# Moving weight slabs of the last layer between its stages: gate products into the scan groups, scan output products into the drain

## The chip, the cores and the metric

The kernel runs on the 8 cores of one Trainium2 chip. Four cores share one request of 256 tokens; every core works out most of the network for all 256 tokens of its request and, towards the end, only its own 64. The metric is the device time of the slowest core in microseconds. Before the change it was 1348.36 us, the median of three runs (1346.96 to 1348.69).

A core has a matrix engine (TensorE; PE in the rows, and PEld for its loading of weights), VectorE (DVE), ScalarE (ACT), GpSimd (POOL) and SyncE (SP), and transfer engines that bring data from the device's memory (DMA). The engines run their own instruction streams in order and wait for each other through semaphores.

## The reference, cut to what matters

Two layers, each a feed-forward block, a mixing block and another feed-forward block, then a last normalisation. The change is in the mixing block of the second layer:

```python
u = _rms_norm(x, mix_norm[i])
proj = u @ w_in[i]
p_glu, p_z, p_xbc, p_dt, p_gate = jnp.split(proj, splits, axis=-1)
y_a = _conformer_branch(p_glu, ...)   # a * sigmoid(gate), depthwise convolution of 31 taps, layer norm, silu, @ conf_w_out
y_b = _ssd_branch(p_z, p_xbc, p_dt, ...)   # convolution of 5 taps, scan in both directions over 8 groups, gated norm, @ ssd_w_out
g_a, g_b = jnp.split(jax.nn.sigmoid(p_gate + gate_bias[i]), 2, axis=-1)
x = x + (g_a * y_a + g_b * y_b) @ w_o[i]
x = x + 0.5 * _swiglu(_rms_norm(x, ffn2_norm[i]), ffn2_w_up[i], ffn2_w_down[i])
```

A scan position needs every token before it (or behind it, in the other direction), but its output is needed only for the core's own tokens in this last layer.

## The kernel before

**Weights.** They come in slabs of 128 x 1024 numbers, 512 KB. In the last layer's mixing block and all behind it a slab is used once, in the order of the list that `slab_order` builds. SyncE has one load per slab in its stream, in that order; each waits until TensorE has finished the slab that held the same slot before (`tail_free`). There are 16 slots in `wtail`, and 3 in `far_slots`, 1 in `front_slot` and 6 in `late_slots` join on the way: 26. So a slab's load can be issued when TensorE has finished the one 26 places ahead of it.

**Stages of the last layer's mixing block and behind** (178 slabs):

- *narrow*: 40 slabs (`TAIL[0:5]`: C, conv_gate, conv_a and twice z), products for the core's own tokens; `steps` count these slabs. ScalarE and VectorE work out dt beside them (`dt_steps`), and the rows for the scan go out to memory and back through `own_image`.
- *groups* 0 to 7: 3 slabs each, B and the two halves of x of one scan group, for all 256 tokens (line 1977, 128x128 weights, 256 columns). The function `group(L, g, ...)` of each engine has eight steps t and works on three groups at once: the slabs of group g, the scan of group g - 1, the norm of group g - 2. TensorE's order in a group is: slab B (t 0), scores (2000), transposes of x (2008), first x slab (t 1), group sum (2016), segment sums (1911, 1916), own x picked out by a product with a 0/1 matrix `sel` (2029), second x slab (t 2), y of the scan (1938, t 4).
- *drain*: `group` for g = 8 and 9, which have no slabs of their own. In its steps lie the 16 slabs of the gates: gate_b, eight, then gate_a, eight.
- *scan* (16 slabs of ssd_w_out), *conf* (8), *out* (8), then the second feed-forward block: *up* (40), *half_up* (4), *down* (22).

Slabs of narrow, the gates, and all from scan on have the core's own 64 tokens as TensorE's weights and 512 columns of the slab as moving data (line 2070, two products per slab). When such a stage is complete, ScalarE copies its bank out (`evacuate`, 1091), TensorE turns it by four transposes (`turn`, 2094), and ScalarE or VectorE uses it (`use`): for the gates, eight Tanh on ScalarE (1122).

**Chain through one group.** TensorE's group sum gives ScalarE the mean square (`group_root`, with a table load of its own, 761); ScalarE then copies out x (1052, 1054) and applies Exp to the four segment banks (`decays`, 975); VectorE adds the two directions (1509), multiplies by the scores (1520); TensorE makes y (1938); VectorE gates it (1530, 1533). Between these VectorE runs the convolution of 5 taps (1499, four operations for each of B and the two x) and the conformer's convolution of 31 taps: per unit of 128 channels two taps on ScalarE (`unit_ends`), 29 on VectorE (`unit_tap`, 1482), handed out over the steps by the table `TAPS_AT_OWN`. The transposes of x (2008) wait for the Silu of x (937), which waits for its convolution.

**Banks.** The four segment sums use banks 2, 3, 5 and 7, x's transposes and the own x bank 6, the gates banks 0 and 1, which the groups' slabs use as well.

## Time and profile before

| | us |
|---|---|
| time, median of 3 runs | 1348.36 |
| the profiled execution's own time | 1348.41 |
| its span on the slowest core (core 4) | 1345.7 |
| narrow stage, start to the groups' first slab | 1011.8 to 1074.2 |
| groups 2 to 6, from transposes to transposes | 14.5 each |
| start of up to the last slab of down | 1250.0 to 1339.1 |
| TensorE busy, whole span | 1272.9 (95%) |
| VectorE busy, whole span | 913.0 (68%) |
| transfers, whole span | 201 GB/s read from memory |

All times of a row are counted from the start of the span. TensorE's busy time counts an instruction until its result is out, so that it reads high; PEld shows better when the engine takes up work. A matrix product in 32-bit numbers leaves two records, so a slab of 128x128 weights is 16 records (x16) and a slab of own tokens 4 (x4). A row of waits names what ended the wait.

### The profile page before, as it was taken

The page shows a single profiled execution, that of the slowest core. Times are in us where ns is not written, and L with a number is a line of the kernel's source. Part 1 is how long each engine was busy: PE and PEld are TensorE (multiplying, and loading weights), DVE is VectorE, ACT ScalarE, POOL GpSimd, SP SyncE. Part 2 cuts the span into 40 slices and gives each one's busy share as a digit, 9 for nine tenths or more (in the row PEclk, how much of TensorE's full clock was granted, in tenths as well). Part 3 has the DMA queues.
Part 4 walks back from the last instruction along what each step waited for, and adds up shares of the span by engine and source line. Part 5 has one row for each costly group of instructions (what it writes and reads, how often), then busy time and mean ns, then how long its engine had stood idle before and what let it go on. Part 6 is the DMA issues. An engine that isn't in the chain of part 4 may idle for free.

```text
span 1345.7 us, 23989 instructions; the slowest of 8 cores (1338.9 to 1345.7 us)
## 1 busy us (share of the span) xinstructions
PE 1272.9 (95%) x9344; PEld 1105.2 (82%) x9344; DVE 913.0 (68%) x1819; ACT 689.8 (51%) x1193; POOL 53.4 (4%) x103
## 2 busy tenths in 40 slices
PE   5999999899999999999999999999999999999975
PEld 5999998899888899989999999999982388853321
DVE  5656578899999998767657576666686078971010
ACT  6534357577766775646434456444451256653201
POOL 1011500200000000000000000000000100000000
PEclk9999999899999999999999999999998999989999
DMA  8788754354444446555656556656579994459997
GB/s 261 207 261 237 214 174 151 126 182 140 137 150 175 140 140 205 172 160 169 188 177 182 173 180 209 200 164 197 151 221 321 329 334 127 122 171 331 332 336 252
DMA packets 78592, 272.43 MB, mean 202 GB/s; under 512 B 10432, under 2 KB 12032, under 8 KB 78480
## 3 DMA queue, kind: packets, MB, share of 16 engines
q1 hardware_dynamic: 71968, 257.20, 60.2%
q0 software_dynamic: 4784, 12.66, 3.0%
q8 instruction: 74, 1.21, 0.4%
q10 hardware_dynamic: 1728, 1.06, 0.3%
q14 instruction: 38, 0.31, 0.1%
HBM read 263.99 MB, written 6.88 MB: 201 GB/s over the span
## 4 chain that ended last, share of the span: by engine, by line
PE 46%; DVE 11%; DMA 6%; ACT 5%; issue 3%; ACTq 0%; SPq 0%; DVEq 0%
PE bank L1798 33%; PE bank L2070 7%; PE bank L1977 3%; DMA late_slots<-in_slabs 3%; DVE bc L1499 3%; DMA wtail<-in_slabs 3%; DVE wlo L1272 2%; DVE cacc L1482 2%; ACT whi L770 1%; PE bank L2076 1%; ACT L761 1%; DVE M L1520 1%; PE bank L2094 0%; PE bank L2008 0%; DVE acc L1283 0%
## 5 line engine op out<-in xcount | busy, mean ns | idle before, releaser
L1272 DVE TENSOR_TENSOR wlo<-wraw,whi 128x1024 fp32r<-128x1024 f32 x297 | 362.4, 1220 | 52.6 <-ACT whi L770 52.5
L1798 PE MATMUL bank<-uhi,whi 128*128 128x256 f32 x1280 | 372.5, 291 | 20.5 <-DVE ulo L1339 13.9
L770 ACT ACTIVATE whi<-wraw 128x1024 fp32r<-128x1024 f32 x297 | 312.0, 1051 | 115.6 <-PE bank L1798 108.7
L1798 PE MATMUL bank<-ulo,whi 128*128 128x256 f32 x1280 | 364.8, 285 | 0.0
L1798 PE MATMUL bank<-uhi,wlo 128*128 128x256 f32 x1280 | 364.5, 285 | 0.0
L1798 PE MATMUL bank<-hhi,whi 128*128 128x256 f32 x1008 | 286.9, 285 | 3.5 <-DVE hlo L1365 1.8
L1798 PE MATMUL bank<-hlo,whi 128*128 128x256 f32 x1008 | 285.2, 283 | 0.0
L1798 PE MATMUL bank<-hhi,wlo 128*128 128x256 f32 x1008 | 285.2, 283 | 0.0
L1798 PEld LDWEIGHTS bank<-uhi,whi 128*128 128x128 f32 x1280 | 248.1, 194 | 26.4 <-DVE ulo L1339 13.9
L1798 PEld LDWEIGHTS bank<-ulo,whi 128*128 128x128 f32 x1280 | 248.4, 194 | 1.0
L1798 PEld LDWEIGHTS bank<-uhi,wlo 128*128 128x128 f32 x1280 | 248.2, 194 | 0.0
L1798 PEld LDWEIGHTS bank<-hhi,whi 128*128 128x128 f32 x1008 | 193.4, 192 | 5.1 <-DVE hlo L1365 2.2
L1798 PEld LDWEIGHTS bank<-hlo,whi 128*128 128x128 f32 x1008 | 193.4, 192 | 0.1
L1798 PEld LDWEIGHTS bank<-hhi,wlo 128*128 128x128 f32 x1008 | 193.4, 192 | 0.0
L1482 DVE SCALAR_TENSOR_TENSOR cacc<-vp,prm,cacc 128x256 f32<-128x256 f32 (+1 forms) x464 | 148.7, 379 | 0.0
L1499 DVE SCALAR_TENSOR_TENSOR bc<-xpad,prm,bc 128x256 f32<-128x256 f32 x224 | 107.9, 481 | 22.3 <-ACT xpad L1054 18.8
L1373 DVE TENSOR_TENSOR fa<-bank,rbc 128x256 f32<-128x256 f32 x66 | 28.0, 425 | 69.2 <-PE bank L1798 59.9
L1379 DVE TENSOR_TENSOR fb<-bank,rbc 128x256 f32<-128x256 f32 x66 | 28.0, 424 | 61.0 <-PE bank L1798 61.0
L855 ACT ACTIVATE fa<-fa 128x256 f32<-128x256 f32 x66 | 27.7, 419 | 68.9 <-DVE fa L1373 68.8
L858 ACT ACTIVATE uhi<-fb 128x256 fp32r<-128x256 f32 x44 | 18.4, 417 | 80.6 <-DVE fb L1382 80.6
L1977 PE MATMUL bank<-cv,wtail 128*128 128x256 f32 x256 | 58.0, 382 | 0.0
L1807 PE MATMUL bank<-mix,wraw 128*128 128x256 f32 x256 | 58.0, 379 | 0.0
(333 smaller groups left out, 1423.0 us busy)
## 6 DMA issues: line engine op xcount, KB each, us to landing
wraw<-in_slabs SPq DMA_DIRECT2D x292, 512.0 KB, 4.5
wtail<-in_slabs SPq DMA_DIRECT2D x120, 512.0 KB, 9.8
late_slots<-in_slabs SPq DMA_DIRECT2D x30, 512.0 KB, 16.9
far_slots<-in_slabs SPq DMA_DIRECT2D x21, 512.0 KB, 15.6
wraw<-in_slabs SPq DMA_DIRECT2D x24, 384.0 KB, 3.3
all_image<-cv POOLq DMA_DIRECT2D x7, 512.0 KB, 5.7
front_slot<-in_slabs SPq DMA_DIRECT2D x7, 512.0 KB, 16.4
seg<-all_image POOLq DMA_DIRECT2D x8, 384.0 KB, 3.5
```

Source lines behind the costliest of these rows:

```text
L770: a_.activation(whi[:, t % RING, :], wraw[:, t % RAWS, :], ACT.Copy).then_inc(hi_ready, 1)
L855: a_.activation(fa[:, j, w], fa[:, j, w], ACT.Silu).then_inc(silu_ready, 1)
L858: a_.activation(h[0][:, i, w], fb[:, j, w], ACT.Copy).then_inc(hhi_ready, 1)
L1272: v_.tensor_tensor(wlo[:, t % RING, :], wraw[:, t % RAWS, :], f32(whi[:, t % RING, :]), ALU.subtract).then_inc(lo_ready, 1)
L1373: v_.tensor_tensor(fa[:, j, w], bank[2 * j][:, w], rbc[:, w], ALU.mult).then_inc(fa_ready, 1)
L1379: v_.tensor_tensor(fb[:, j, w], bank[2 * j + 1][:, w], rbc[:, w], ALU.mult).then_inc(ab_free, 1)
L1482: v_.scalar_tensor_tensor(out=dst, in0=src, scalar=prm2[:, L, by:by + 1], in1=dst, op0=ALU.mult, op1=ALU.add).then_inc(unit_tap_done, 1)
L1499: v_.scalar_tensor_tensor(out=dst, in0=src, scalar=prm2[:, L, at:at + 1], in1=dst, op0=ALU.mult, op1=ALU.add).then_inc(cv_ready if k == TA ...
L1798: ins = t_.matmul(out[:, 0:w.stop - w.start], a[:, slot, cols], b[:, at + k, w], start=start and k == 0 and a is whi and b is hi, stop=sto ...
L1807: ins = t_.matmul(out[:, w], wraw[:, s % RAWS, chunk(k)], normed(0)[:, k, w], start=k == 0, stop=k == nk - 1)
L1977: ins = t_.matmul(bank[conv_bank(G, j)][:, 0:T], weights_of(at)[:, chunk(k)], normed(L)[:, k, :], start=k == 0, stop=k == KD - 1)
L2070: ins = t_.matmul(bank[bank_at(i)][b * OWN:(b + 1) * OWN, 0:columns], tail_operand(what, k), weights_of(s)[:, at:at + columns], start=k == ...
```

## The change

- **Order of slabs.** In `slab_order` and on TensorE the gate slabs move from the drain into groups 0 to 7, two in each, at t = 3 and t = 6; a group reads 5 slabs. The drain's steps take the 16 scan slabs.
- **Gates.** Both accumulate in bank 7. gate_b is copied out, turned and put through its Tanh in group 4 (t = 0, 1 and 2 on ScalarE, TensorE, ScalarE), gate_a in group 8. Its first slab (group 4, t = 3) waits for the use of gate_b, since they share the bank (`sum_free(before(i))`).
- **Segment banks** are 2, 3, 5 and 6; scan, conf, out and up take banks 0, 1, 5, 7 in turn.
- **Own x.** The product with `sel` goes, with `sel` itself. At t = 0 of a group VectorE picks the own 64 columns of each half of x by four multiply-adds with `mine`, a 0/1 row of the core's place among its four (`choose_x`), as soon as x is through its Silu.
- **Conformer's convolution.** Units 0 and 1 are worked out in the narrow stage (58 taps of VectorE, two of ScalarE for each unit; the two for unit 2 as well), units 2 to 7 in the groups, 12 taps at t = 0 and 10 at t = 1; none are left in the drain.
- **Masks.** The four products that put -1e9 on forbidden places had the 128x128 identity as weights and the mask as moving data; now 64 rows of the transposed mask are the weights and 64 rows of the identity, repeated, the moving data.
- **Layer norm of the conformer.** Its mean is summed after the fourth scan slab in bank 7 and its squares after the ninth, in the same bank; its root shares a table load with the last group's.

```diff
@@ slab_order
-        if what == "gate_b" and m == 0:
+        if what == "gate_b":
             for g in range(NG):
                 for col in (C_B + g * P, C_X + g * 2 * P, C_X + (2 * g + 1) * P):
                     stationary("w_in", L, 0, KD, col)
+                for at in (2 * g, 2 * g + 1):
+                    order.append([("w_in", L, at % KD, (C_GB, C_GA)[at // KD] + t * P, P) for t in EVEN_ODD])
...
-        TAPS_AT_OWN = [(14, 11, 0, 0, 0, 0, 0, 0)] * (NG - 1) + [(15, 12, 1, 1, 0, 0, 0, 0), (15, 9, 1, 1, 2, 0, 0, 0)]
+        TAPS_AT_OWN = [(12, 10, 0, 0, 0, 0, 0, 0)] * NG + [(0,) * 8] * 2
+        NARROW_UNITS = 2
...
-        SEG_OWN = ((2, 3), (5, 7))
+        
+        def seg_own(c, d):
+
+            return bank[(2, 3, 5, 6)[2 * c + d]][:, 0:HPG * OWN]
...
-            return (1, 0, 1, 0, 1)[i] if i < I_GATE else (0, 1, 0, 1)[i - I_GATE] if i < I_OUT else (4, 5, 0, 1)[(i - I_OUT) % 4]
+            return (1, 0, 1, 0, 1)[i] if i < I_GATE else 7 if i < I_SCAN else (0, 1, 5, 7)[(i - I_SCAN) % 4]
@@ ScalarE
+            def tail_in_group(g, t):
+
+                if g < NG and t in (3, 6):
+                    at = 2 * g + t // 6
+                    tail_step(I_GATE + at // KD, at % KD)
+                if g in (NG // 2, NG) and t == 0:
+                    evacuate(I_GATE + g // NG)
+                if g in (NG // 2, NG) and t == 2:
+                    use(I_GATE + g // NG)
+                if g >= NG:
+                    at = 8 * (g - NG) + t
+                    tail_step(I_SCAN, at)
+                    tail_norm(at)
...
+                            if 8 * i + q in narrow_ends:
+                                unit_ends(L, narrow_ends[8 * i + q])
@@ VectorE
+                def choose_x():
+                    dve.wait_ge(bc_ready, conv_n(H, 3) + 1)
+                    need(dve, xd_ready, H * 2)
+                    for q in range(SHARERS):
+                        tokens, by = bc[:, 2:4, q * OWN:(q + 1) * OWN], mine[:, q:q + 1]
+                        if q == 0:
+                            v_.tensor_scalar(x_own, tokens, by, None, ALU.mult).then_inc(x_chosen, 1)
+                        else:
+                            dve.wait_ge(x_chosen, (H - LAST * NG) * SHARERS + q)
+                            v_.scalar_tensor_tensor(out=x_own, in0=tokens, scalar=by, in1=x_own, op0=ALU.mult, op1=ALU.add).then_inc(x_chosen, 1)
+
                 for t in range(8):
+                    if t == 0 and ssd and own(L):
+                        choose_x()
...
+                            at = 5 * (8 * i + q - 28)
+                            for tap in narrow_taps[max(at, 0):max(at + 5, 0)]:
+                                unit_tap(L, *tap)
@@ TensorE
-                                t_.matmul(bank[SEG_OWN[c][d]][:, 0:HPG * OWN].rearrange("p (h i) -> p h i", h=HPG), identr[:, :],
-                                          never_own[:, d, c, :].unsqueeze(1).broadcast_to([P, HPG, OWN]), start=True, stop=False)
+                                half = slice(d * OWN, (d + 1) * OWN)
+                                t_.matmul(seg_own(c, d).rearrange("p (h i) -> p h i", h=HPG), never_own[half, c, :],
+                                          identr[half, half].unsqueeze(1).broadcast_to([OWN, HPG, OWN]), start=True, stop=False)
...
+                    if own(L) and g in (NG // 2, NG) and t == 1:
+                        turn(I_GATE + g // NG)
...
-                    elif gate is not None and own(L):
-                        tail_step(I_GATE + g - NG, t)
+                    elif g >= NG and own(L):
+                        tail_step(I_SCAN, 8 * (g - NG) + t)
+                        tail_norm(8 * (g - NG) + t)
+                    elif own(L) and t in (3, 6):
+                        at = 2 * g + t // 6
+                        tail_step(I_GATE + at // KD, at % KD)
...
-                        if own(L):
-
-                            need(pe, xd_ready, H * 2)
-                            for j in range(2):
-                                for c in range(NC):
-                                    ins = t_.matmul(bank[6][:, j * OWN:(j + 1) * OWN], xT[:, c, chunk(j)], sel[:, c, MID],
-                                                    start=c == 0, stop=c == NC - 1)
-                            ins.then_inc(xs_ps, 1)
...
+            def tail_norm(e):
+
+                if e == 3:
+                    pe.wait_ge(gate_ready, LAST * 2 * KD + 2 * KD)
+                    pe.wait_ge(unit_done, LAST * NG + NG)
+                    for k in range(KD):
+                        ins = t_.matmul(bank[7][:, 0:OWN], ones[:, :], cv_own[:, k, :], start=k == 0, stop=k == KD - 1)
+                    ins.then_inc(mu_ps, 1)
```

TensorE's stream in a group of the last layer before the change, from the transposes of x of one group (2008, weights `ident`) to the scores (2000); `cv` is the normalised input, `late_slots` a slab's slot:

```order
L2008 MATMUL bank<-ident,bc 128x128 x4
L1977 MATMUL bank<-cv,late_slots 128x256 x8
L2016 MATMUL bank<-sq,ones 128x64
L1911 MATMUL bank<-never_own,identr 128x256 x4
L1916 MATMUL bank<-seg 128x256 x4
L2029 MATMUL bank<-sel,xT 128x64 x4
L1977 MATMUL bank<-cv,late_slots 128x256 x8
L1938 MATMUL bank<-M,xT 64x64 x8
L1977 MATMUL bank<-cv,late_slots 128x256 x8
L2000 MATMUL bank<-c_own,bc 128x64 x2
```

The same place after the change, in group 4, where line 2067 is the transposes of x, 2162 the turn of gate_b, 2036 a group's slab, 2124 a gate slab (`tno`, own tokens) and 1991 y:

```order
L2067 MATMUL bank<-ident,bc 128x128 x4
L2162 MATMUL bank<-ident,wide 128x128 x4
L2036 MATMUL bank<-cv,late_slots 128x256 x8
L2075 MATMUL bank<-sq,ones 128x64
L1964 MATMUL bank<-identr,never_own 128x256 x4
L1969 MATMUL bank<-seg 128x256 x4
L2036 MATMUL bank<-cv,far_slots 128x256 x8
L2124 MATMUL bank<-far_slots,tno 64x512 x2
L1991 MATMUL bank<-M,xT 64x64 x8
L2124 MATMUL bank<-far_slots,tno 64x512 x2
L2036 MATMUL bank<-cv,front_slot 128x256 x8
L2059 MATMUL bank<-c_own,bc 128x64 x2
```

The product with `sel` is gone, and a gate slab stands on either side of y; the turn is in group 4 alone.

TensorE in the drain before, from the transposes of group 8 on; 2070 with `tno` are gate slabs:

```order
L2008 MATMUL bank<-ident,bc 128x128 x4
L2070 MATMUL bank<-front_slot,tno 64x512 x2
L2016 MATMUL bank<-sq,ones 128x64
L1911 MATMUL bank<-never_own,identr 128x256 x4
L1916 MATMUL bank<-seg 128x256 x4
L2029 MATMUL bank<-sel,xT 128x64 x4
L2070 MATMUL bank<-wtail,tno 64x512 x6
L1938 MATMUL bank<-M,xT 64x64 x8
```

The drain after the change; 2124 with `y_own` are scan slabs, 2162 is the turn of gate_a, 2149 the sum for the conformer's mean:

```order
L2067 MATMUL bank<-ident,bc 128x128 x4
L2162 MATMUL bank<-ident,wide 128x128 x4
L2124 MATMUL bank<-wtail,y_own 64x512 x2
L2075 MATMUL bank<-sq,ones 128x64
L1964 MATMUL bank<-identr,never_own 128x256 x4
L1969 MATMUL bank<-seg 128x256 x4
L2124 MATMUL bank<-late_slots,y_own 64x512 x4
L2149 MATMUL bank<-cv_own,ones 128x64 x8
L2124 MATMUL bank<-late_slots,y_own 64x512 x2
L1991 MATMUL bank<-M,xT 64x64 x8
```

A turn stands ahead of the second slab, and the mean's sum between the fourth slab and the fifth.

VectorE at the start of a group before, from the group sum (1538) over the conformer's taps (1482) and B's convolution (1499) to the sum of the decays (1509):

```order
L1538 TENSOR_TENSOR sq<-sq 128x64
L1482 SCALAR_TENSOR_TENSOR cacc<-vp,prm,cacc 128x64 x14
L1499 SCALAR_TENSOR_TENSOR bc<-xpad,prm,bc 128x256
L1482 SCALAR_TENSOR_TENSOR cacc<-vp,prm,cacc 128x64
L1499 SCALAR_TENSOR_TENSOR bc<-xpad,prm,bc 128x256
L1482 SCALAR_TENSOR_TENSOR cacc<-vp,prm,cacc 128x64 x2
L1499 SCALAR_TENSOR_TENSOR bc<-xpad,prm,bc 128x256
L1482 SCALAR_TENSOR_TENSOR cacc<-vp,prm,cacc 128x64
L1499 SCALAR_TENSOR_TENSOR bc<-xpad,prm,bc 128x256
```

After the change, where lines 1578 and 1581 choose x, 1588 is the group sum, 1510 a conformer tap and 1536 the convolution:

```order
L1578 TENSOR_SCALAR cacc<-bc,mine 128x128
L1581 SCALAR_TENSOR_TENSOR cacc<-bc,mine,cacc 128x128 x3
L1588 TENSOR_TENSOR sq<-sq 128x64
L1510 SCALAR_TENSOR_TENSOR cacc<-vp,prm,cacc 128x64 x12
L1536 SCALAR_TENSOR_TENSOR bc<-xpad,prm,bc 128x256
L1510 SCALAR_TENSOR_TENSOR cacc<-vp,prm,cacc 128x64
L1536 SCALAR_TENSOR_TENSOR bc<-xpad,prm,bc 128x256
L1510 SCALAR_TENSOR_TENSOR cacc<-vp,prm,cacc 128x64 x2
```

Four operations stand ahead of the group sum and the taps, and 12 taps follow instead of 14.

## Rows read from the trace of the kernel before

**Rows 1.** The cores: span and mean granted clock of TensorE.

```profile
core 4: 1345.7 us, clock 0.986
```

**Rows 2.** The chain that ended last: start, us, what, records.

```profile
1207.17 7.02 PE bank L2070 x32
...
1214.78 1.73 PE bank L2109 x16
...
1319.31 18.55 DMA wtail<-in_slabs
1337.99 1.09 PE bank L2070 x4
```

**Rows 3.** Stretches: length, engines' busy time, granted clock, share of transfer engines, GB/s.

```profile
core 4: us, PE busy (x) PEld busy (x) DVE busy (x) ACT busy (x) POOL busy (x), PEclk, DMA share, GB/s
1131.39:1145.91 14.52, 14.42 (x91) 12.39 (x91) 12.94 (x49) 9.85 (x25) 0.55 (x1) 1.00 0.39 122
1189.45:1205.50 16.05, 16.05 (x76) 8.13 (x76) 11.50 (x55) 5.21 (x14) 0.00 (x0) 0.71 0.49 154
1260.00:1300.00 40.00, 33.55 (x155) 10.92 (x155) 4.47 (x8) 7.59 (x13) 0.00 (x0) 1.00 1.00 335
1300.00:1338.50 38.50, 27.39 (x130) 8.25 (x126) 1.84 (x4) 2.96 (x6) 0.00 (x0) 1.00 0.96 322
```

**Rows 4.** SyncE's issues in order of time: start, us, slots, count.

```profile
1192.52 0.33 SPq L650 DMA_DIRECT2D front_slot<-in_slabs  x1
1198.41 15.28 SPq L650 DMA_DIRECT2D wtail<-in_slabs  x16
...
1308.03 12.62 SPq L650 DMA_DIRECT2D wtail<-in_slabs  x8
```

**Rows 5.** Instructions in order of time, one group: start, us; idle before in brackets.

```profile
1131.13 2.23 DVE L1482 SCALAR_TENSOR_TENSOR cacc<-vp,prm,cacc 128x64 f32<-128x64 f32 x11
...
1135.45 0.54 PEld L1911 LDWEIGHTS bank<-never_own,identr 128*128 128x128 f32 x4
...
1136.45 0.97 PEld L2029 LDWEIGHTS bank<-sel,xT 128*128 128x128 f32 x8
...
1138.90 0.42 DVE L1509 TENSOR_TENSOR M<-M,bank 128x256 f32<-128x256 f32 x1 [1.15 <-ACT bank L975]
1139.04 0.40 ACT L975 ACTIVATE bank<-bank 128x256 f32<-128x256 f32 x1
...
1141.08 0.59 PEld L1938 LDWEIGHTS bank<-M,xT 128*64 128x64 f32 x16 [0.42 <-issue]
...
1143.37 2.04 DVE L1499 SCALAR_TENSOR_TENSOR bc<-xpad,prm,bc 128x256 f32<-128x256 f32 x4
...
1145.91 0.42 PEld L2008 LDWEIGHTS bank<-ident,bc 128*128 128x128 f32 x4 [0.19 <-ACT bc L937]
```

**Rows 6.** Instructions in order of time, end of group 7 and the drain.

```profile
1185.54 1.08 PE L2070 MATMUL bank<-far_slots,tno 128*64 128x512 f32 x4 [0.18 <-ACT xpad L1054]
...
1189.45 1.11 PE L2008 MATMUL bank<-ident,bc 128*128 128x128 f32 x4 [1.12 <-ACT bc L937]
1190.50 1.98 PE L2070 MATMUL bank<-front_slot,tno 128*64 128x512 f32 x4
...
1195.75 0.39 ACT L975 ACTIVATE bank<-bank 128x256 f32<-128x256 f32 x1
...
1196.40 4.00 PE L2070 MATMUL bank<-wtail,tno 128*64 128x512 f32 x12
...
1207.51 1.28 ACT L1122 ACT_TABLE_LOAD   x1
...
1208.81 1.75 ACT L1122 ACTIVATE mix_own<-bank,hbias 128x64 f32<-128x64 f32 x8
```

**Rows 7.** The same of core 6: the drain's transposes, and SyncE's issue.

```profile
1186.17 0.66 PE L2008 MATMUL bank<-ident,bc 128*128 128x128 f32 x4 [1.12 <-ACT bc L937]
...
1191.14 15.77 SPq L650 DMA_DIRECT2D wtail<-in_slabs  x16
```

**Rows 8.** VectorE's first instruction of group 0.

```profile
1078.73 2.05 DVE L1499 SCALAR_TENSOR_TENSOR bc<-xpad,prm,bc 128x256 f32<-128x256 f32 x4 [16.00 <-ACT xpad L1054]
```

More of the change, by code:

```diff
@@ L102, in slab_order @@
                     stationary("w_in", L, 0, KD, col)
+                for at in (2 * g, 2 * g + 1):
+                    order.append([("w_in", L, at % KD, (C_GB, C_GA)[at // KD] + t * P, P) for t in EVEN_ODD])
+        if what in ("gate_b", "gate_a"):
+            continue
         for q in range(n):
@@ L404, in trunk @@
         taps_of, ends_of = [], []
-        for table in [TAPS_AT] * LAST + [TAPS_AT_OWN]:
-            every_tap = iter([(u, k) for u in range(NG) for k in range(ENDS, DWK)])
-            taps_of.append([[list(itertools.islice(every_tap, n)) for n in row] for row in table])
+        for L, table in enumerate([TAPS_AT] * LAST + [TAPS_AT_OWN]):
+            first, ahead = (NARROW_UNITS, 0) if own(L) else (0, 1)
+            every_tap = iter([(u, k) for u in range(first, NG) for k in range(ENDS, DWK)])
+            taps_of.append([[]] * ahead + [[list(itertools.islice(every_tap, n)) for n in row] for row in table])
             assert next(every_tap, None) is None
-            at = {tap: 8 * (g + 1) + t for g, row in enumerate(taps_of[-1]) for t, some in enumerate(row) for tap in some}
+            at = {tap: 8 * g + t for g, row in enumerate(taps_of[-1]) for t, some in enumerate(row) for tap in some}
             ends_of.append({})
-            for u in range(NG):
-                step = max(8 * u + 4, at[u - 2, DWK - 1] + 2 if u >= 2 else 0)
+            for u in range(first + 1 if own(L) else 0, NG):
+                step = max(2 if own(L) else 8 * u + 4, at.get((u - 2, DWK - 1), -2) + 2)
                 assert step < at[u, ENDS] and step not in ends_of[-1]
                 ends_of[-1][step] = u
+        narrow_taps = [(u, k) for u in range(NARROW_UNITS) for k in range(ENDS, DWK)]
+        narrow_ends = {28: 0, 30: 1, 36: 2}
         C_EARLY = 5
@@ L998, in group @@
                         split(s4 + t // 4, t % 4)
-                    if gate and own(L):
-                        tail_step(I_GATE + g - NG, t)
+                    if own(L):
+                        tail_in_group(g, t)
                     if t == 1 and norm and ssd:
@@ L1034, in group @@
                             at = L * XT_ + g * 2 + j - 2
-                            src = bank[6][:, j * OWN:(j + 1) * OWN] if own(L) else bc[:, 2 + j, :]
+                            src = x_own[:, j, :] if own(L) else bc[:, 2 + j, :]
                             a_.activation(yz[:, j, w], src, ACT.Copy, scale=dskip[:, at:at + 1]).then_inc(xd_ready, 1)
@@ L1604, in tail_step @@
                         c_tap_of(at)
-                if i not in (0, I_GATE) and q == (0 if at_once(i - 1) else turn_at(i) + 1):
+                if i not in LONE and q == (0 if at_once(i - 1) else turn_at(i) + 1):
                     use(i - 1)
@@ L2040, in tail_step @@
                 what, m, n = TAIL[i]
[L2041 removed]
+                s = slab_at(i, q)
                 if q == 0 and i and at_once(i - 1):
@@ L2087, in tail_step @@
                     ins.then_inc(x_tm_ps, 1)
+            def tail_norm(e):
[5 more added lines that the diff above has]
+                    ins.then_inc(mu_ps, 1)
+                if e == 8:
+                    pe.wait_ge(lsq, LAST * KD + 1)
+                    for k in range(KD):
+                        ins = t_.matmul(bank[7][:, OWN:2 * OWN], ones[:, :], m_own[:, k, :], start=k == 0, stop=k == KD - 1)
+                    ins.then_inc(lst_ps, 1)
             def turn(i):
```

187 lines of the change are left out of this document (90 added, 97 removed).

## Prediction

> **What bounds the kernel now.** I read the cores first: core 4 ends last with a span of 1345.7 us [rows 1]. The profiled execution took 1348.41 us, 2.7 more than that span and 0.05 from the median of the runs, 1348.36, so the sum below is made on core 4's trace and carries over to the median as it stands.
>
> The chain of waits from its end comes next. From 1260 us on it is made of weight transfers; the last one waited for ends at 1337.99, where the last slab's product starts [rows 2]. In that stretch the transfer engines are full (shares 1.00 and 0.96) and TensorE is idle for 6.5 + 11.1 = 17.6 us [rows 3]. The same view of one scan group shows the reverse: share 0.39, 122 GB/s against 335. The end is late because too much is still to be loaded, and in the groups loading stands nearly still: the slots are full, and SyncE issues a load only when a slot has been read.
>
> Where loading gets going again is in SyncE's own rows: one slab at 1192.52, the next at 1198.41, and from there one after another [rows 4]. On TensorE 1192.52 is the end of the second gate slab of the drain (1190.50 + 1.98), and 1198.41 lies in the run that starts at 1196.40, one half-speed slab later: the end of the third [rows 6]. From 1198.41 on SyncE issues 86 slabs (three rounds of 16 + 6 + 3 + 1, of which the rows show the first 16, and the last 8), and the last is there at 1337.99: 139.6 us, **1.62 us each**. I call the third slab the knee: after it TensorE frees slots faster than 1.62 (eight slabs in 7.02 [rows 2]). The end is the moment of the knee, plus 1.62 for every slab still to be issued, plus an unchanged rest.
>
> **1. Fewer slabs behind the knee.** The 16 gate slabs are read in groups 0 to 7 instead of the drain. The slots stay 26, so at the end of the groups 16 more slabs have been loaded: the load that the third drain slab releases has 70 issues to come, not 86. 16 x 1.62 = **-26.0 us**, if the groups lasted as long. Loading has room for five slabs a group: 5 x 1.62 is 8 us of 14.5.
>
> **2. Groups that last longer.** A gate slab costs TensorE between 0.88 (7.02 / 8 [rows 2]) and 1.08 (alone, at 1185.54 [rows 6]); I take 1.0, since here it stands alone between other shapes. The product with sel, which goes, takes 0.97 [rows 5].
> Group 0 waits for nothing else: +2.0. Group 1 loses sel as well: +1.0.
> Groups 2 to 6: the second x slab ended at 1140.7 (the start of y at 1141.08 less its idle 0.42); without sel it ends at 1139.7, and the gate slab behind it at 1140.7. That is still before 1141.08, when y can start, because y hangs on ScalarE's decays and on VectorE: this slab is free. From y to the next group's transposes are 4.83 us, 0.19 of them idle [rows 5]; the second slab adds 1.0 - 0.19 = 0.8. Five groups: +4.0. In group 7 no B slab is left ahead of the transposes, which wait for VectorE's convolution of x as before: 0.
> Group 4 has more. TensorE turns gate_b (four transposes, 0.66 by those of [rows 7]), and the first slab of gate_a goes into the same bank 7, so it waits for ScalarE's eight Tanh, which stand behind the decays. On the rows of one group: decays end at 1139.44, 1140.1 with the turn; load 1.30 (1207.51 to 1208.81) and eight Tanh 1.75 give 1143.15 [rows 5, 6]. TensorE is there at 1139.7 + 0.66 and waits 2.8. Behind that slab stand y, VectorE's gating for it, and TensorE's B slab: y starts at 1144.15 instead of 1141.74, 2.4 later, and with the turn **+3.1**.
> In the rows the first Tanh starts 1.30 after its load began, with no gap behind the load's 1.28 [rows 6]. The Trainium skill (ScalarE: Activation LUTs, What ACT_TABLE_LOAD costs) adds a drain of about 1.38 us to every load. By that page's figure group 4 and the drain would each lose 1.4 more, and the estimate would be 1338.6; the trace does not agree, and the rows decide.
> A wait like this may cost clock. In the last group, after a wait of 1.12, the granted clock of core 4 fell to half: the transposes at 1189.45 took 1.11, in core 6 0.66, and the mean to 1205.5 was 0.71 [rows 3, 6, 7]. From those transposes to the knee core 4 needed 8.96, core 6 4.97 [rows 4, 6, 7], so a fall costs 4.0. In group 4 it can cost 0 to 4; I take **+2.0**.
> The groups together: 2 + 1 + 4 + 3.1 + 2 = **+12.1**.
>
> **3. The drain.** The third slab is no longer the knee: after the fourth scan slab TensorE sums the convolution's mean in bank 7 and waits there for gate_a's eight Tanh. The decays of the drain ended at 1195.75 + 0.39 = 1196.14, 6.7 after the transposes [rows 6]. Now gate_a's turn is ahead of them, 1.1 at half clock: 7.8. Load and Tanh, 3.05: 10.85. The mean, 1.73 [rows 2]: 12.6. The fifth slab, 0.9: 13.5, or 4.5 behind the old knee (8.96), with two slabs fewer to come (3.2): **+1.3**. With a clock that stays up it would be 2 less.
>
> **4. Put at nothing.** VectorE's choice of x is four dependent operations on 128x128, a form that the trace lacks. Nearest rows: 64 wide at a pitch of 0.20 (11 in 2.23), and dependent ones 256 wide at 0.51 (4 in 2.04) [rows 5]. Ends 0.8 and 2.0 (not below zero, all four are added); I take 1.4, as the size lies between. They wait up to 0.5 for the last Silu (1145.41 to 1145.91), and three conformer taps go (0.6): net 1.3, at most 1.9. What hides it is VectorE's idle 1.15 ahead of its sum of decays [rows 5] and the 0.8 by which TensorE is later. With that cover gone each 0.1 costs 0.6 over six groups.
> 58 taps (12 us) move into VectorE's 16.0 us of waiting before group 0's convolution [rows 8]. They delay the last rows of dt, and with them POOL's segment loads and SyncE's first late slot, by a few us; segments are first read in group 1, and loading has time to spare. If ScalarE has to wait for the first unit there, group 0 starts up to 1 later.
> The masks as 64-row products move the same 256 columns, four in 0.54 [rows 5]: 0, at most half of that won or lost per group, and the decays behind them wait for a table load anyway. The fourth segment bank (6) also takes x's transposes, whose copy the segments waited for already. The constants are one load fewer, which nothing on TensorE waits for.
>
> **Sum.** -26.0 + 12.1 + 1.3 = -12.6; 1348.4 - 12.6 = **1335.8 us**. TensorE's own stream gains only about 2 (16 slabs x 0.88 = 14 less 12), but of its 17.6 us of idle time at the end 10.6 are enough: transfers still end last. The forecast's own range: slabs at 0.88 and the clock up in both places (-1 - 2 - 2) give 1331; the clock's whole price, slabs at 1.08, group 0 a little later and a margin of 2 (+2 + 1 + 1 + 2) give 1342.
>
> **Rivals.**
> *TensorE ends last.* If its idle time at the end were not for transfers, only its 2 us would count: 1346.4. For: it is busy 33.6 of 40 us there. Against: the chain names transfers. 5%.
> *VectorE bounds the groups.* At 0.7 an operation the choice nets 2.7 against a cover of 1.95, some 0.7 in each of six groups: 1340. For: it stands ahead of the taps and of the group sum. Against: the ends above. 8%.
> *The clock stays up* in group 4 and the drain, as in core 6, and slabs cost 0.88: 1330.8. For: fewer idle gaps. Against: core 4 fell here. 10%.
> *Half clock in the groups* is the slower side: gate slabs of 64 columns between waits hold TensorE at 1.2 instead of 2.4 GHz. A us at half clock loses 0.5, so from 25 us of it the gain is gone; half of groups 2 to 7, 46 us, is +23: 1359. For: the fall above. Against: a group with idle 0.42 and 0.19 ran at 1.00 [rows 3, 5], and the change fills both. 7%.
> The Trainium skill (TensorE: Matmul & The Clock Gate, HAM oscillation — how this bites in real kernels) describes a clock that falls anew in every burst of matrix work between waits. By that rule this last rival would be the likely one; the group's 1.00 does not agree with it.
> The forecast has 70%.
>
> **Chances.** 0.2%, 2.7 us, is about what a measurement of this kernel can tell from no change. Faster: 70 + 8 + 10 = 88%; no change 5%; slower 7%. For 8 in 10 the range takes in the forecast, VectorE and the clock that stays up: 1330 to 1343.
>
> **What would show it.** Right: groups 2, 3, 5 and 6 of about 15.3 us, group 4 of about 18 with TensorE waiting for ScalarE's Tanh; 70 issues of SyncE after the third drain slab, 68 after the fifth, and no gap longer than a slab behind that; the last slab near 1325. Wrong: groups of 14.5 still (more gain), TensorE waiting for VectorE's choice, a granted clock below 1.00 in groups 2, 3, 5 or 6, or a TensorE that no longer waits for transfers after 1260.

## The result and the profile after

The changed kernel takes 1335.93 us (median of 8 runs, 1334.52 to 1337.74), the kernel before beside it 1348.0 (1346.91 to 1350.16): a ratio of 0.9911, 95% interval 0.990 to 0.9922, 12.1 us less. The forecast was 1335.8. Where a run below is told by single executions, cores of one chip half ran at a lower clock all through in the others, and those are left out.

The cores of the profiled execution (span, mean granted clock):

```profile
core 0: 1332.9 us, clock 0.988
...
core 4: 1333.3 us, clock 0.986
core 5: 1327.8 us, clock 0.995
```

Core 4 is the slowest again, 12.4 us shorter than in [rows 1]. Its chain that ended last, from the drain on (start, us, what, records), answers to [rows 2]:

```profile
1205.39 1.75 ACT ga_own L1163 x8
1207.19 2.80 PE bank L2149 x16
...
1220.70 7.88 PE bank L2124 x36
...
1281.10 18.52 DMA late_slots<-in_slabs
1299.62 0.14 issue
1299.76 0.17 PE bank L2124
1299.92 20.46 DMA wtail<-in_slabs
1320.38 0.14 issue
1320.52 6.22 PE bank L2124 x20
```

Transfers still stand at the end, but from 1281 on and no longer from before 1260: between, TensorE's slabs (L2124) are the chain. The two streams have come close. The stretches answer to [rows 3] (length, busy time of each engine, granted clock, share of the transfer engines, GB/s):

```profile
core 4: us, PE busy (x) PEld busy (x) DVE busy (x) ACT busy (x) POOL busy (x), PEclk, DMA share, GB/s
1119.15:1134.28 15.13, 15.09 (x93) 11.58 (x92) 13.69 (x49) 10.40 (x26) 0.55 (x1) 1.00 0.69 243
1134.28:1153.77 19.49, 16.99 (x96) 12.80 (x96) 15.58 (x57) 12.27 (x32) 0.55 (x1) 0.91 0.49 148
...
1260.00:1300.00 40.00, 35.55 (x178) 12.41 (x176) 5.33 (x11) 4.63 (x10) 0.00 (x0) 1.00 0.99 330
```

The first row is group 3: 15.13 us where a group took 14.52, at full clock, with the transfer engines at 0.69 instead of 0.39. That is the change at work, loading goes on in the groups. The second row is group 4, 19.49 us at a clock of 0.91. After 1260 TensorE is idle for 4.45 of 40 us; before it was 6.45.

SyncE's issues on core 4, in order of time, answer to [rows 4]:

```profile
1202.83 14.07 SPq L670 DMA_DIRECT2D late_slots<-in_slabs  x6
...
1211.94 0.33 SPq L670 DMA_DIRECT2D late_slots<-in_slabs  x1
...
1217.43 4.65 SPq L670 DMA_DIRECT2D far_slots<-in_slabs  x3
1222.61 0.33 SPq L670 DMA_DIRECT2D front_slot<-in_slabs  x1
1223.46 17.02 SPq L670 DMA_DIRECT2D wtail<-in_slabs  x16
...
1294.58 11.72 SPq L670 DMA_DIRECT2D wtail<-in_slabs  x8
```

The third drain slab releases the load at 1202.83, and with that one 70 are to come (6 + 3 + 1, two rounds of 26, 8); the fifth releases the one at 1211.94 (the third of the six), and 68 are to come.

Where the time is lost stands in the order of time on core 4: in group 4, in an ordinary group (6), and in the drain.

```profile
1138.97 1.28 ACT L781 ACT_TABLE_LOAD   x1 [2.66 <-PE bank L2075]
...
1142.76 1.28 ACT L1163 ACT_TABLE_LOAD   x1
...
1144.05 1.75 ACT L1163 ACTIVATE mix_own<-bank,hbias 128x64 f32<-128x64 f32 x8
...
1145.85 1.14 PE L2124 MATMUL bank<-far_slots,tno 128*64 128x512 f32 x4 [2.50 <-ACT mix_own L1163]
...
1168.23 0.29 DVE L1578 TENSOR_SCALAR cacc<-bc,mine 128x128 f32<-128x128 f32 x1 [0.48 <-ACT bc L977]
...
1168.56 1.12 DVE L1581 SCALAR_TENSOR_TENSOR cacc<-bc,mine,cacc 128x128 f32<-128x128 f32 x3
...
1176.38 0.42 DVE L1546 TENSOR_TENSOR M<-M,bank 128x256 f32<-128x256 f32 x1 [0.40 <-ACT bank L996]
...
1198.52 0.66 PE L2067 MATMUL bank<-ident,bc 128*128 128x128 f32 x4 [1.69 <-ACT bc L977]
...
1207.19 2.80 PE L2149 MATMUL bank<-cv_own,ones 128*128 128x64 f32 x16 [3.54 <-ACT ga_own L1163]
1209.92 1.98 PE L2124 MATMUL bank<-late_slots,y_own 128*64 128x512 f32 x4
```

In brackets stands the idle time ahead of an instruction, and who ended it. TensorE waits twice for the Tanh of a gate: 2.50 in group 4 for gate_b's (mix_own), 3.54 ahead of the mean in the drain for gate_a's (ga_own). Behind the second wait the granted clock falls to half, 1.2 GHz: the mean takes 2.80, the slab behind it 1.98 instead of 0.9. ScalarE has 2.66 idle in group 4 ahead of the root's table load, which the Tanh doesn't use, since it stands behind the decays.

### The profile page after: what moved, and what is told of

It reads as the page before. It is cut to its first block, busy times and chain, and to the rows that moved or that the text cites. A ratio compares the mean times of both kernels' runs of the same rounds, so it can differ in the third digit from the quotient of the medians.

```text
span 1333.3 us, 23901 instructions; the slowest of 8 cores (1327.8 to 1333.3 us)
## 1 busy us (share of the span) xinstructions
PE 1262.8 (95%) x9280; PEld 1096.3 (82%) x9280; DVE 923.3 (69%) x1851; ACT 690.0 (52%) x1193; POOL 53.4 (4%) x103
## 4 chain that ended last, share of the span: by engine, by line
PE 52%; DVE 9%; ACT 4%; DMA 3%; issue 3%; ACTq 0%; DVEq 0%
PE bank L1850 33%; PE bank L2124 9%; PE bank L2036 6%; DVE wlo L1308 2%; DVE cacc L1510 2%; DMA wtail<-in_slabs 2%; DVE bc L1536 1%; DMA late_slots<-in_slabs 1%; ACT whi L790 1%; PE bank L2130 1%; PE bank L2162 1%; PE bank L1991 1%; DVE M L1557 0%; ACT L781 0%; DVE acc L1319 0%
## 5 line engine op out<-in xcount | busy, mean ns | idle before, releaser
L1308 DVE TENSOR_TENSOR wlo<-wraw,whi 128x1024 fp32r<-128x1024 f32 x297 | 362.4, 1220 | 52.8 <-ACT whi L790 52.8
L2036 PE MATMUL bank<-cv,wtail 128*128 128x256 f32 x288 | 65.8, 383 | 0.0
L2036 PEld LDWEIGHTS bank<-cv,wtail 128*128 128x128 f32 x288 | 53.4, 190 | 11.3 <-issue 4.1
```

The lines of the kernel that those rows point to most:

```text
L1308: v_.tensor_tensor(wlo[:, t % RING, :], wraw[:, t % RAWS, :], f32(whi[:, t % RING, :]), ALU.subtract).then_inc(lo_ready, 1)
L2036: ins = t_.matmul(bank[conv_bank(G, j)][:, 0:T], weights_of(at)[:, chunk(k)], normed(L)[:, k, :], start=k == 0, stop=k == KD - 1)
```

## Experiments

Two theories were to be told apart. **Knee**: the end is the moment from which slots come free faster than slabs arrive, plus a slab's time for each load to come; so a wait of TensorE ahead of that moment costs its whole length, and one behind it nothing as long as TensorE has idle time there. **Rivals**: TensorE's own stream sets the end; or the waits in question only change places. Spans are given as the mean over those cores of all timed executions whose mean clock was 0.985 or more: 1330.9 for the changed kernel (58 cores), 1341.8 for the kernel before. Experiments 1 to 4, then 5, 7, 8 and 10, then 6, 9 and 11 ran on three different chips, and the kernel before beside them had mean spans of 1341.8, 1342.0 and 1343.1; a difference of about one microsecond between experiments on different chips therefore shows nothing by itself. A second measure leaves out where the groups start and how long they last: the stretch behind the groups, from the drain's transposes to the end of the span, as the mean over the cores of the profiled execution with a clock of 0.985 or more. It is 155.7 us before the change and 134.1 after it.

**1. gate_b's Tanh earlier** (group 4 alone).

```diff
-                if g in (NG // 2, NG) and t == 2:
+                if g in (NG // 2, NG) and t == (1 if g < NG else 2):
                     use(I_GATE + g // NG)
```

> The changed kernel with one number changed: in group 4 ScalarE takes gate_b's eight Tanh at t = 1, ahead of the group's root, instead of t = 2, behind the decays; group 8 stays. In the changed kernel's trace ScalarE is idle for 2.66 us there, and table load plus Tanh are 1.28 + 1.75 = 3.03 us. Theory A, TensorE's wait for the bank and the fall of its clock behind the wait are what group 4 costs: the wait goes, the clock stays at 1.00, and group 4 lasts 15.1 (the other groups) + 0.6 (the turn) = 15.7 us instead of 19.5. The knee, and with it the end, comes 3 to 4 us earlier: about 1332.5 against 1335.9. Rival B, the Tanh only change places on ScalarE: the root, the decays and y come 3 us later, group 4 lasts 17.5 to 18, and the time is 1334 to 1335. Rival C, a group more or less is given back later by the transfers, as their total and not the knee counts: 1335.9, no change.

Measured: 1333.01 us, ratio 0.9894 (0.988 to 0.9909). Group 4 lasts 15.57 on core 4 (transposes at 1131.85 and 1147.42), and the mean span is 1327.0, 3.9 less. Group 4 lost 3.92 on core 4 and about as much on the five other cores whose clock had fallen, 2.34 on cores 2 and 7 (17.91 before); the stretch behind the groups stayed as it was (134.4). The slowest core gained less (2.9): in the profile cores 6 and 7 ran the end of the kernel at a clock of 0.81 and ended at 1333.1 and 1332.7, the others between 1325.7 and 1329.8. Theory A.

**2. gate_a's Tanh earlier** (drain alone): the same line with `t == (2 if g < NG else 1)`.

> The changed kernel with one number changed: in the drain ScalarE takes gate_a's eight Tanh at t = 1, ahead of the last group's root and decays, instead of t = 2; group 4 stays as changed. Theory A, the mean's wait for the Tanh (3.54 us) and the half clock behind it hold the knee: Tanh end some 4 us earlier, the mean starts without a wait, decays and y come 1.9 later than now and TensorE waits about 1 us for y; the load that the fifth slab of the drain releases goes out about 8 us after the transposes instead of 13.4. 67 or 68 slabs at 1.6 follow, so the end comes 4 to 5 us earlier: about 1331.5. Rival B, the later decays take the wait's place: TensorE waits for y instead of the Tanh, and only 1 to 2 us are won: 1334 to 1335. Rival C, TensorE ends last and only its own time counts: it loses the wait and the half clock too, so the end comes 3.5 to 5 earlier, but TensorE then no longer waits for transfers at the end.

Measured: 1328.54 us, ratio 0.986 (0.9843 to 0.9876); mean span 1324.6, 6.3 less, with the wait gone and the clock at 1.00 from 1180 to 1220 on all eight cores. That is more than the expected 4 to 5; the stretch behind the groups, 128.9, is 5.2 shorter. Theory A. Rival C falls too: after 1225 TensorE of core 4 still waits 12.7 us for transfers (11.5 in the changed kernel).

**3. Both**: `t == 1`.

> Both of the two edits before: the Tanh of both gates at t = 1. Theory A (knee plus 1.6 us for each slab to come): the two gains add, 7 to 9 us, 1327 to 1329 against 1335.9; the clock is 1.00 in group 4 and in the drain; the last 68 slabs still take 1.6 each, and TensorE still waits for transfers at the end. Rival B (ScalarE's order only moves the wait): 1332 to 1335. Rival C (once the knee is early enough TensorE itself ends last): the gains add to less than their sum, and the waits for transfers after 1260 go from some 11 us to under 3.

Measured: 1326.09 us (1324.53 to 1326.5), ratio 0.984 (0.9825 to 0.9854), 9.8 below the changed kernel; mean span 1321.9, 9.0 less. The stretches of group 4 and of the drain, and what stands in them, on core 4:

```profile
1134.27:1149.83 15.56, 15.52 (x96) 12.01 (x96) 13.46 (x48) 11.10 (x31) 0.55 (x1) 1.00 0.56 185
1194.58:1210.00 15.42, 15.42 (x106) 8.68 (x108) 4.77 (x15) 7.42 (x24) 0.00 (x0) 1.00 0.76 256
```

```profile
1136.17 1.76 ACT L1163 ACTIVATE mix_own<-bank,hbias 128x64 f32<-128x64 f32 x8
1138.96 1.28 ACT L781 ACT_TABLE_LOAD   x1 [1.03 <-PE bank L2075]
...
1194.58 0.66 PE L2067 MATMUL bank<-ident,bc 128*128 128x128 f32 x4 [1.68 <-ACT bc L977]
...
1199.64 2.00 PE L2149 MATMUL bank<-cv_own,ones 128*128 128x64 f32 x16
...
1202.54 0.70 PE L1991 MATMUL bank<-M,xT 128*64 128x64 f32 x16
```

Group 4 is 3.93 shorter, its clock 1.00. The Tanh need no table load of their own in the new place: the expectation's 3.03 us are 1.76, and the root's load starts at the same point of the group, with 1.03 idle left ahead of it. In the drain the mean stands 5.06 behind the transposes, not 8.67, without a wait. In the waits of this core after 1225, 12.7 us are still for transfers (11.5 in the changed kernel), so both streams moved together, as the knee says. On cores 0 and 3 the clock did fall in the drain, behind the transposes' wait (0.75 and 0.78 from 1190 to 1200); on the other six it stayed at 1.00. The two gains apart, 3.9 and 6.3, add to 1.2 more than 9.0; as that sum uses the changed kernel's own mean twice, the 1.2 doesn't tell against adding.

**4. Less to load** (on the changed kernel).

```diff
-                sp.dma_start(weights_of(s), slabs[s]).then_inc(tail_in_of(s), 16)
+                n = 4 * P if 0 <= s - S_TAIL[I_UP] < 8 else 8 * P
+                sp.dma_start(weights_of(s)[:, 0:n], slabs[s][:, 0:n]).then_inc(tail_in_of(s), 16)
```

> The changed kernel with half of the columns of eight slabs not loaded: the first eight slabs of the up projection, whose loads go out right behind the knee; TensorE reads the old contents there, so these products are not the reference's. All else, TensorE's instructions too, is as changed. Theory A, transfers end last: four slabs' worth less at 1.6 us, 6.4 us less: 1329.5. Rival, TensorE ends last: its stream is unchanged, so 1335 to 1336.

Measured: 1336.05 us (the middle one of three executions, 1335.03 to 1338.93), ratio 0.9923 (0.9902 to 0.9944), by the slowest core no gain at all. The cores' rows say why. The same stretches on cores 6 and 5 of one execution:

```profile
1260.00:1300.00 40.00, 40.00 (x168) 14.10 (x169) 4.47 (x8) 7.68 (x13) 0.00 (x0) 0.81 1.01 341
1300.00:1320.00 20.00, 20.00 (x88) 7.03 (x86) 1.84 (x4) 2.88 (x5) 0.00 (x0) 0.81 0.89 302
...
1260.00:1300.00 40.00, 35.09 (x180) 12.53 (x176) 5.19 (x10) 4.05 (x9) 0.00 (x0) 1.00 1.00 333
1300.00:1320.00 20.00, 14.07 (x58) 3.69 (x56) 0.69 (x1) 2.50 (x4) 0.00 (x0) 1.00 0.78 268
```

Core 6 (the first two rows) has TensorE busy all the time at 0.81: there the rival holds, TensorE ends last, and it ends at 1334.3. Core 5 (the last two) waits for transfers, and ends at 1325.4. Over the cores at full clock the mean span is 1326.3, 4.6 less. So the slowest core can't decide here; the same cut was made on experiment 3, where no core had a mean clock below 0.989.

**5. The same cut on experiment 3.**

> The kernel with both gates' Tanh at t = 1 (1326.1, all cores at a clock of 0.989 or more), with half of the columns of the first eight slabs of the up projection not loaded, so those products use old contents. The same cut on the changed kernel brought six cores down to spans of 1324 to 1330, but cores 6 and 7, whose granted clock was 0.81 from 1216 us on, stayed at 1334 and 1333. Theory A, with the clock up transfers end last: four slabs' worth at 1.6 us, 6.4 less: 1319.7; TensorE's idle time after 1260 us goes from some 13 us to 7. Rival, TensorE's stream from the knee sets the end also at full clock: 1325 to 1326.

Measured: 1323.3 us, mean span 1318.9, 3.0 less than experiment 3 and 4.0 less than experiment 7, which ran on the same chip: between the two. Core 4 right behind the knee:

```profile
1204.00:1208.00 4.00, 4.00 (x27) 2.31 (x23) 0.00 (x0) 0.00 (x0) 0.00 (x0) 1.00 0.92 264
1208.00:1212.00 4.00, 4.00 (x20) 1.40 (x21) 1.17 (x3) 3.68 (x7) 0.00 (x0) 1.00 0.72 241
1212.00:1216.00 4.00, 4.00 (x21) 1.16 (x17) 0.00 (x0) 3.15 (x9) 0.00 (x0) 1.00 0.82 241
```

The transfer engines stand idle for a fifth of these 12 us (shares 1.00, 0.95, 0.99 in experiment 3): half slabs are loaded faster than TensorE frees slots there, and what is won is partly lost in waiting for slots. The knee moved back.

**6. The same cut further behind the knee**: `16 <= s - S_TAIL[I_UP] < 24`.

> The kernel with both gates' Tanh at t = 1 (1326.1), with half of the columns of eight other slabs not loaded, the third eight of the up projection (16 to 23), so those products use old contents. The first eight, cut before, gave 2.8 us; their loads stand right at the knee, and the transfer engines' share fell to 0.72 to 0.92 between 1204 and 1216 us, as slots came free too slowly there. Theory A, behind the knee each slab costs 1.6 us: with the cut further back all of 4 x 1.6 = 6.4 us comes through: 1319.7, with full transfers from the knee on. Rival, TensorE's stream ends last once some 3 us of loading are gone: 1323 again, with the waits for transfers at the end gone too.

Measured: 1321.19 us in one execution, 4.9 less than experiment 3 (another, with cores 4 and 5 at a mean clock of 0.98, took 1326.55); mean span over 20 cores 1316.5, 5.4 less, on a chip where the kernel before is 1.3 slower. Most of the 6.4 comes through, and TensorE of the slowest core still waits 8.0 us for transfers after 1225, where the rival would have these waits gone. Theory A; whether a slab is worth 1.35 us (5.4 / 4) or the 1.6 taken isn't settled.

**7. Less for TensorE** (on experiment 3): `for b in range(1 if 0 <= s - S_TAIL[I_UP] < 16 else 2)`.

> The kernel with both gates' Tanh at t = 1 (1326.1), with the second half of the columns of 16 slabs of the up projection left out on TensorE (32 of 64 products of 512 columns, 16 x 0.44 = 7.0 us less of its stream, its outputs there old contents); all loads are as before. Theory A, transfers end last: slots come free a little earlier, but the last slabs land when they did: 1325 to 1326. Rival, TensorE's stream sets the end: 7 less, 1319.

Measured: 1326.9 us (1325.17 to 1330.83); mean span 1322.9, 1.0 more. But the edit did not shorten TensorE's stream, so it does not test the rival. Eight slabs of up in the chain of core 4, first in experiment 3, then here:

```profile
1235.39 7.09 PE bank L2124 x32
...
1235.58 7.05 PE bank L2124 x16
```

Half of the records are gone, and the time is the same. In experiment 3's trace the records of a slab's two products start within 0.01 us of each other: the two run side by side, and leaving one out saves nothing, so the 7.0 us of the expectation were never taken out. What speaks against the rival at full clock are experiments 4, 5 and 6: TensorE's instructions are as before, only loading is less, and the end comes 4.6, 3.0 and 5.4 earlier. A shorter stream of TensorE behind the knee was not tried. For timing this run is experiment 3 once more on another chip (the stretch behind the groups is 128.6, there 128.7), and its 1.0 shows how much such a comparison of spans can be off.

**8. The choice of x done twice** (on experiment 3; the waits count eight instead of four).

```diff
-                    for q in range(SHARERS):
+                    for i in range(2 * SHARERS):
+                        q = i % SHARERS
```

> The kernel with both gates' Tanh at t = 1 (1326.1), with VectorE's choice of own x done twice in a row (eight dependent operations instead of four, same result). The four took 0.29 + 1.12 = 1.41 us in the changed kernel's trace, and VectorE's idle time ahead of its sum of decays is 0.40 in groups 2, 3, 5 and 6, where it was 1.15 before the change; TensorE starts y 0.04 us after its gate slab. Theory A, the cover is nearly used up: 1.41 - 0.40 = 1.0 of it goes into y and so into each of groups 2 to 7, about 6 us in all: 1332, with TensorE waiting for VectorE ahead of y. Rival, the choice is still hidden beside TensorE's work (another idle time or fewer taps in the way): under 1 us, 1326 to 1327.

Measured: 1329.5 and 1328.8 us, 3 more; mean span 3.5 more. Group by group on core 4, from transposes to transposes: groups 3, 5 and 6 last 15.87 instead of 15.13 (+0.74), group 2 +0.2, group 4 +0.05, group 7 +0.35, 2.8 in all, nearly what the end lost (2.5 against experiment 7, on the same chip). TensorE's only wait between 1155 and 1190 us, where the changed kernel has none:

```profile
PE bank L1992 <- DVE M L1557: 2.0, 3, 0.8
```

Of 1.41 us, 0.67 are hidden. Between the two: the cover was larger than the 0.40 that the expectation read, and used up all the same.

**9. The 58 taps back in the groups** (on experiment 3): `TAPS_AT_OWN` rows of (16, 13) instead of (12, 10), `NARROW_UNITS = 0`.

> The kernel with both gates' Tanh at t = 1 (1326.1), with the 58 conformer taps of the first two units taken back from the narrow stage into the groups: 29 taps in each group instead of 22, all ahead of VectorE's sum of decays, 7 x 0.20 = 1.4 us more in each of groups 0 to 7. The choice of x done twice added the same 1.41 and made groups 3, 5 and 6 longer by 0.74, group 2 by 0.2, group 4 by 0.05, group 7 by 0.35, 2.8 in all. Theory A, VectorE has 0.67 us to spare ahead of y, whatever fills it: the same 0.7 in the ordinary groups, 2.8 to 4 in all: 1329 to 1330. Rival, the taps fill VectorE's waits for the convolutions of B and x, which the choice can't: under 0.3 a group, 1326 to 1327.

Measured: 1329.5, 1329.8 and 1330.1 us; mean span 1325.9, 4.0 more, on the chip where the kernel before is 1.3 slower. Groups 3, 5, 6 and 7 are 0.62 longer, group 4 0.19, group 2 0.09, 2.8 in all. Theory A: of these 1.4 us about 0.8 are hidden, of the choice's 1.41 it was 0.67, so VectorE's slack is nearly the same whatever draws on it.

**10. Two scan slabs ahead of the last transposes** (on experiment 3).

```diff
-                        tail_step(I_SCAN, 8 * (g - NG) + t)
+                        for e in {0: (0, 1, 2), 1: (), 2: ()}.get(8 * (g - NG) + t, (8 * (g - NG) + t,)):
+                            tail_step(I_SCAN, e)
```

> The kernel with both gates' Tanh at t = 1 (1326.1), with the second and third scan slab of the drain moved on TensorE ahead of the last group's scores and transposes, where TensorE waits 1.69 us for ScalarE's Silu of x. Theory A (the knee, here the first slabs of the drain, sets the end): the wait is filled, the two loads go out some 3 to 5 us earlier and all of the drain 1.7: 1324.4. Rival, the last group's own chain (transposes, masks, decays, y) sets the drain and not TensorE's stream: under 0.5 us, 1326.

Measured: 1324.69 us (1323.84 to 1325.52); ratio 0.9808, with a wide interval (0.9752 to 0.9863); mean span 1320.9, 1.0 less than experiment 3 and 2.0 less than experiment 7, on the same chip. The wait of 1.69 is gone, but TensorE of core 4 now waits 0.57 ahead of the group's sum and 1.16 ahead of y, which are as long together: from the transposes to the turn of the scan product it is 23.2 us as in experiment 3, and only the two loads go out earlier. The sign is theory A's, the size smaller than the interval can show by itself. It is the fastest version that still works out the reference, 11 us below the changed kernel.

**11. The sixth scan slab ahead of y as well**: also `4: (4, 5), 5: ()`.

> The kernel with both gates' Tanh at t = 1 and the second and third scan slab ahead of the last group's transposes (1324.3 without its disturbed run), with also the sixth scan slab moved ahead of y, where TensorE waits 1.16 us for VectorE. Theory A (knee): one more load goes out about 2 us earlier and the drain is 0.9 to 1.2 shorter: 1323.3. Rival, the transfers have no use for it, since the first slabs of the drain already come free as fast as 1.6 us each: 1324.3, no change that can be measured.

Measured: 1324.88 and 1325.55 us, mean span 1320.7, 0.2 less: no change that can be told. The wait ahead of y fell from 1.16 to 0.30 on core 4, and from the transposes to the turn of the scan product TensorE needs 22.4 us instead of 23.2, but the stretch behind the groups is 127.8 as against 127.7. That fits the rival, that slots already come free fast enough there. But as the kernel before is 1.1 slower on this chip than on that of experiment 10, a gain of 0.9 isn't excluded.

## Why the prediction came out, point by point

The total came out, 1335.9 for 1335.8, but not by its own sizes: three terms missed, and their misses cancelled. On core 4: the groups start 1.2 earlier (1073.01, 1074.20 before), which no term forecast and which is chance (in the mean of the eight cores 1071.6, before 1071.3); they last 10.25 longer, the fifth slab's load goes out 13.42 behind the transposes, 4.46 later than the old knee's 8.96, from there to the end of the last product it is 1326.73 - 1211.94 = 114.8 where it was 1339.07 - 1198.41 = 140.7, and the rest is the same: -1.2 + 10.25 + 4.5 - 25.9 = -12.4.

**Step 1, fewer slabs behind the knee: right in mechanism and counts, mis-sized.** 70 and 68 issues stand in SyncE's rows as forecast, and experiments 4 to 6 show, at full clock, that the end moves with the loading while TensorE's stream stays as it is. But 18 slabs less behind the knee were worth 25.9, not 29.2 (18 x 1.62). "No gap longer than a slab" behind the fifth missed: the next load goes out 2.6 later (1214.54), and around the sum of squares there is a gap of 2.9 (1217.43 to 1220.37). In the kernel before the transfer engines were at 0.98 between 1200 and 1220; now they are at 0.52. The knee isn't a point but a stretch, here up to about 1223.

**Step 2, longer groups: right in kind, 1.85 too much.** Forecast and measured: group 0 +2.0 and +2.06 (16.27, before 14.21); group 1 +1.0 and +0.79; groups 2, 3, 5, 6 +0.8 each and +0.61; group 4 +5.9 (0.8 + 3.1 + 2.0) and +4.97; group 7 0 and -0.02. An ordinary group has next to no wait of TensorE now (0.04 ahead of y): the slabs filled the idle 0.42 and 0.19 of [rows 5], and 15.13 is TensorE's stream. In group 4 the wait was 2.50 (forecast 2.8), and the clock fell on six of eight cores. What the fall costs stands beside it: on cores 2 and 7, without it, group 4 took 17.9, so 1.6 of the assumed 2.0. What the step did not ask is whether the wait was needed: experiment 1 took all of it out by one number.

**Step 3, the drain: the sum right, by wrong parts.** The knee stood 13.42 behind the transposes (13.5 forecast). But the clock did not fall at the transposes, though they waited 1.69 (1.12 in [rows 6]); the Tanh ended 8.62 behind them, not 10.85. It fell behind the mean's wait of 3.54, and mean and slab took 2.80 and 1.98 where 1.73 and 0.9 were put. The place of the fall was the step that failed, and that the sum came to 13.4 all the same was luck. The clock fell in every core's drain; without that wait it stayed up on all eight cores in experiment 2 and on six in experiment 3.

**Step 4, put at nothing: held, with the room that was forecast.** VectorE's choice takes 0.29 + 1.12 = 1.41 (1.4 forecast). It is hidden, with 0.67 to spare (experiment 8); the forecast's cover less its net cost left 1.95 - 1.3 = 0.65. It would not be hidden with all 58 taps back: with 29 taps a group the groups are 2.8 us longer (experiment 9). The kernel before had 25 a group, 3 more than now; by 0.20 a tap that is 0.6, which might just have fitted, an estimate that was not tried. The first unit's wait in the narrow stage is 3.74 on VectorE, and the groups start no later. The masks' four products take 0.50 on TensorE, before 0.72 (their weight loads 0.30, before 0.54): some 0.2 a group is won where 0 was put.

**The rivals.** "TensorE ends last" is false at full clock (experiments 4 to 6) and true on a core at 0.81 (experiment 4). "VectorE bounds the groups" is false by 0.67 us. "Half clock in the groups" did not happen: groups 2, 3, 5 and 6 ran at 1.00 on all cores. What the Trainium skill (TensorE: Matmul & The Clock Gate, HAM oscillation) tells of, beside that rival in the prediction, are waits for transfers longer than the bursts of matrix work between them. A group here idled 0.42 and 0.19 of its 14.5 us, so that rule did not make the rival a likely one. The load of Tanh's table took 1.28, and the first Tanh started 1.29 behind its start (1142.76, 1144.05), so the drain that the Trainium skill (ScalarE: Activation LUTs, What ACT_TABLE_LOAD costs) adds is again not in the rows.

## What to carry over

Where loading bounds the end and slots bound loading, a wait of TensorE ahead of the knee can cost its full length however full the engines look (experiments 1 and 2). Behind it TensorE has idle time to spend: cores of the kernel before that ran there at a clock of 0.81 ended only 1.0 later in the mean. So look for the last moment at which slots come free slower than slabs arrive, and clear the waits ahead of it. A bank that changes owner makes the new owner wait for the old one's last reader; ask then where that reader stands in its engine's order, since moving it into an idle stretch was worth 9 us here, by one number; another bank was not tried. Slack that one edit uses is the slack that the next one counted on: VectorE's 0.67 us would not hold both the choice and all 58 taps. And see in the rows that an experiment took out what it was to take out: half of the products of experiment 7 were gone, and none of the time.

## What the runs showed that was not expected

**A clock between the two levels.** In some executions two neighbouring cores run at a granted clock of 0.81, between the two levels of 1.2 and 2.4 GHz, from the drain to the end. On core 6 of experiment 1 each us from 1216 to 1232 shows 0.81 with TensorE busy, after the two waits of the drain (1.69 and 1.67) and half clock behind each. The kernel before has it as well, and there it costs little: beside experiments 1 to 4 its cores with a mean clock of 0.97 have a mean span of 1342.8 against 1341.8. In its profiled execution cores 2 and 3, at 0.971, ended within a microsecond or two of core 0; core 2:

```profile
1260.00:1300.00 40.00, 40.00 (x164) 14.27 (x160) 3.35 (x6) 6.66 (x11) 0.00 (x0) 0.81 1.01 344
```

TensorE is busy there for all 40 us, where core 4 was idle for 6.45 [rows 3]: the idle time was the reserve for the slower clock. The change and experiment 4 use it up, so the same clock now shows: in the changed kernel cores at 0.97 to 0.98 have a mean span of 1333.5 against 1330.9, in experiment 4 1334.4 against 1326.3. With the drain's wait a mean clock of 0.97 to 0.98 stands in 14 of the changed kernel's 72 core spans and in 10 of experiment 1's 32; in experiments 2 and 3, without the wait, in none of 60. But the wait is not needed for it: in the profile of experiment 11, where no wait in the drain is longer than 0.57, cores 6 and 7 go from 1.00 to 0.81 at about 1230 and stay there. What sets it off stays open. The Trainium skill (TensorE: Matmul & The Clock Gate, Seeing it yourself) tells of a third state beside half and full clock, 13/16 or 81.2%, into which a limit on the current puts a whole die of four cores. The level agrees with the 0.81 of these rows; the whole die does not: in experiment 1, from 1260 to 1300, cores 6 and 7 are at 0.81 and cores 4 and 5, of the same die, at 1.00.

**One table for Silu and Tanh.** At t = 1 the eight Tanh follow the convolution's Silu without a table load (experiment 3), while behind the decays they need one of 1.28 us. Part of what the move gave may be that load; it was not tried by itself.

**A wait alone doesn't fix the clock.** The transposes of the drain waited 1.69 us on core 4 of the changed kernel and of experiment 3, and the clock stayed at 1.00; in experiment 1, after the same wait of 1.69, it fell to half (1.2 GHz) on cores 4 and 6, and in experiment 3 it fell on cores 0 and 3.
